# Rotary half-swap: a TensorE permutation matmul against four ScalarE copies of 32 partitions each

## The diff under test

The permutation matmul, its matrix `rm` and the step ROT are gone. The four ACT instructions that now copy a chunk out of PSUM each read 32 partitions and write the 32 partitions that are the other half of the head, so `qf` holds the swapped chunk. DVE reads the unswapped chunk from the projection's own PSUM bank for the cosine product, and `qf` for the sine product; the bank is released by the cosine product instead of by the ACT copy. The order of the other steps stays.

```diff
@@ make_plan
         if s == 0:
             chunk("QK", HALO, 4)
-            chunk("ROT", HALO, 4)
             chunk("V", HALO, 0)
...
         yield
-        chunk("ROT", s, 4)
         yield
 
     def a2(s):
         for c in range(4):
             chunk("QK", s, c)
-            if c > 0:
-                chunk("ROT", s, c - 1)
             yield ("pf" if (s == 0 and c == 1) else None)
-        chunk("ROT", s, 3)
         yield
         chunk("PU", s, 0)
@@ build_program
-        FREES = {..., "QK": "act_qkf", "ROT": "dve_sin", ...}
+        FREES = {..., "QK": "dve_cos", ...}
@@ tensor
-                    elif k == "ROT":
-                        n = 128 if s == HALO else W
-                        i = nth[("QK",) + st[1:]] % 2
-                        if fresh(seen, "rm", 16):
-                            e.wait_ge(sem("rm"), 16)
-                        e.wait_ge(sem("act_qkf"), nth[("QK",) + st[1:]])
-                        bank_free(st)
-                        e.matmul(bank(bankof[st], n), lhsT=rm[:, :], rhs=qf[i][:, 0:n], start=True,
-                                 stop=True).then_inc(sem("pe_rot"), 1)
@@ scalar
-                        e.activation(out=qf[i][:, 0:n], in_=bank(bankof[st], n), func=AF.Copy).then_inc(sem("act_qkf"), 1)
+                        src = bank(bankof[st], n)
+                        for r in range(0, 128, 32):
+                            e.activation(out=qf[i][r:r + 32, 0:n], in_=src[r ^ 32:(r ^ 32) + 32, :],
+                                         func=AF.Copy).then_inc(sem("act_qkf"), 1)
@@ vector
-                        e.wait_ge(sem("pe_rot"), nth[st])
+                        e.wait_ge(sem("act_qkf"), 4 * nth[st])
...
-                        e.tensor_tensor(out=tf[:, 0:n], in0=bank(bankof[st], n), in1=s_[:, 0:n],
+                        e.tensor_tensor(out=tf[:, 0:n], in0=bank(bankof[st], n), in1=c_[:, 0:n],
+                                        op=ALU.mult).then_inc(sem("dve_cos"), 1)
+                        e.tensor_tensor(out=qf[i][:, 0:n], in0=qf[i][:, 0:n], in1=s_[:, 0:n],
                                         op=ALU.mult).then_inc(sem("dve_sin"), 1)
-                        e.tensor_tensor(out=qf[i][:, 0:n], in0=qf[i][:, 0:n], in1=c_[:, 0:n],
-                                        op=ALU.mult).then_inc(sem("dve_cos"), 1)
```

More of the change, by code:

```diff
@@ L271, in build_program @@
     msk_d = din("masks", [128, 512])
-    idr_d = din("idr", [128, 256])
+    id_d = din("ident", [128, 128])
     out_c = nc.dram_tensor("out_c", [T, D], F32, kind="ExternalOutput").ap()
@@ L298, in build_program @@
         idb = sb("idb", [128, 128], BF16)
-        rm = sb("rm", [128, 128], F32)
         esink = sb("esink", [128, 8], F32)
@@ L345, in pair @@
             return ps[:, i * 512:(i + 2) * 512]
-        FREES = {"TR": "dve_hT", "V": "act_v", "QK": "act_qkf", "ROT": "dve_sin", "HP": "dve_hist", "PU": "act_pu",
+        FREES = {"TR": "dve_hT", "V": "act_v", "QK": "dve_cos", "HP": "dve_hist", "PU": "act_pu",
                  "PZ": "dve_spz", "PW": "dve_gp", "Z": "dve_sz", "S": "act_exp", "PV": "dve_go", "FT": "act_goT",
@@ L399, in _ @@
                 e.dma_start(out=cst[:, :], in_=cst_d[:, :]).then_inc(sem("cst"), 16)
-                e.dma_start(out=rm[:, :], in_=idr_d[:, 128:256]).then_inc(sem("rm"), 16)
-                e.dma_start(out=qf[0][:, 0:128], in_=idr_d[:, 0:128]).then_inc(sem("id"), 16)
+                e.dma_start(out=qf[0][:, 0:128], in_=id_d[:, :]).then_inc(sem("id"), 16)
                 e.dma_start(out=tf[:, 0:512], in_=msk_d[:, :]).then_inc(sem("msk"), 16)
@@ L416, in _ @@
                         if s > 0:
-                            e.wait_ge(sem("dve_rope"), nth[("ROT", s - 1, 3)])
+                            e.wait_ge(sem("dve_rope"), nth[("QK", s - 1, 3)])
                         c0 = 128 + s * W
@@ L474, in _ @@
                         else:
-                            e.wait_ge(sem("dve_rope"), nth[("ROT", HALO, 4)])
+                            e.wait_ge(sem("dve_rope"), nth[("QK", HALO, 4)])
                         e.tensor_tensor(out=pA[:, 1:n], in0=pu[:, 1:n], in1=pu[:, 0:n - 1],
@@ L583, in _ @@
                         t, g = st[2], st[3]
-                        if fresh(seen, "dve_rope", nth[("ROT", s, 3)]):
-                            e.wait_ge(sem("dve_rope"), nth[("ROT", s, 3)])
+                        if fresh(seen, "dve_rope", nth[("QK", s, 3)]):
+                            e.wait_ge(sem("dve_rope"), nth[("QK", s, 3)])
                         bank_free(st)
@@ L758, in _ @@
                 seen = {}
-                nsin = 0
                 e.wait_ge(sem("id"), 16)
@@ L780, in _ @@
                                         op=ALU.mult).then_inc(sem("dve_hT"), 1)
-                    elif k == "ROT":
+                    elif k == "QK":
                         n = 128 if s == HALO else W
-                        i = nth[("QK",) + st[1:]] % 2
+                        i = nth[st] % 2
                         c_, s_ = (csh, snh) if s == HALO else (cs, sn)
@@ L925, in _host_layout @@
     }
[L926 to L930, removed]
+    shared["ident"] = np.eye(128, dtype=f32)
     sidx, tidx = np.meshgrid(np.arange(128), np.arange(128), indexing="ij")
```

## The computation

```python
def apply_rope(t, cos, sin):            # t: (B,S,H,64)
    t1, t2 = jnp.split(t, 2, axis=-1)
    return jnp.concatenate([t1 * cos - t2 * sin, t2 * cos + t1 * sin], axis=-1)

def reference(x, ...):
    h = rms_norm(x, norm_gain[l])
    proj = h @ w_in[l]
    pool_u, pool_z, q, k, v, attn_z, gate_logits = jnp.split(proj, SPLIT_POINTS, axis=-1)
    pooled = causal_multiscale_pool(pool_u)
    pooled = einsum(pooled, pool_w[l]) * pool_scale[l]
    pool_branch = (pooled * silu(pool_z)) @ w_branch_pool[l]
    q, k = apply_rope(q, cos, sin), apply_rope(k, cos, sin)
    o = sliding_window_gqa_with_sinks(q, k, v, attn_sinks[l])      # window 128
    attn_branch = (o * silu(attn_z)) @ w_branch_attn[l]
    gates = sigmoid(gate_logits)
    merged = gates[0] * pool_branch + gates[1] * attn_branch
    return rms_norm(x + merged @ w_out[l], final_gain)
```

## Where the time went without the edit

| | |
|---|---|
| time, median of 3 runs | 504.22 us (502.33 to 504.63) |
| the profiled execution | 504.13 us, span of its slowest core 502.4 us |
| spans of the eight cores | 494.4 to 502.4 us |
| granted PE clock, mean of each core | 0.963 to 0.973 |
| busy in the span: PE | 429.8 us (86%), 2322 matmuls |
| PEld / DVE | 198.9 us (40%) / 246.7 us (49%) |
| ACT / POOL | 176.8 us (35%), 283 instructions / 141.9 us (28%) |
| chain that ended last, by engine | PE 66%, DMA 11%, DVE 7%, issue 6%, POOL 5%, ACT 4% |
| chain by line | projections L522 37%, arrival of w_in 8%, permutation matmul L564 3% |

### Its profile

One profiled execution on the slowest core, in us unless ns is written; L12 is line 12 of the kernel. 1 busy time (PEld: TensorE's weight loads), 2 busy tenths in 40 slices (PEclk: granted clock), 3 DMA queues, 4 the chain that ended last, 5 costly groups with the idle time before them and its releaser, 6 DMA issues.

```text
span 502.4 us, 7294 instructions; the slowest of 8 cores (494.4 to 502.4 us)
## 1 busy us (share of the span) xinstructions
PE 429.8 (86%) x2322; PEld 198.9 (40%) x2322; DVE 246.7 (49%) x351; ACT 176.8 (35%) x283; POOL 141.9 (28%) x202
## 2 busy tenths in 40 slices
PE   0096789879999998999999989999999888999750
PEld 0082244334444444443444445434444433444320
DVE  1041565857465644665666534673445545332232
ACT  2530644422374424233374225133424321312110
POOL 5200342431224422221346131122341612322121
PEclk9997889989999999999999999999999998999895
DMA  8999389999004000342050001430000004400042
GB/s 158 241 240 194 60 152 182 162 169 165 12 13 155 2 0 2 125 169 84 1 157 12 2 0 43 167 126 0 3 1 0 1 22 168 147 2 0 1 146 104
DMA packets 18773, 42.59 MB, mean 85 GB/s; under 512 B 1328, under 2 KB 7088, under 8 KB 18736
## 3 DMA queue, kind: packets, MB, share of 16 engines
q0 software_dynamic: 11824, 21.63, 22.1%
q1 hardware_dynamic: 6912, 20.49, 13.1%
HBM read 46.97 MB, written 8.39 MB: 110 GB/s over the span
## 4 chain that ended last, share of the span: by engine, by line
PE 66%; DMA 11%; DVE 7%; issue 6%; POOL 5%; ACT 4%; DVEq 0%; ACTq 0%; POOLq 0%; SPq 0%
PE ps L522 37%; DMA sb_w_in<-w_in_l 8%; PE ps L655 7%; PE ps L630 5%; PE ps L641 5%; PE ps L534 4%; PE ps L590 3%; PE ps L564 3%; DMA sb_ro<-x_c 1%; PE ps L606 1%; DMA out_c<-sb_ro 1%; POOL sb_pA L476 1%; DVE sb_ro L896 1%; POOL sb_mT L492 1%; DVE sb_sz L875 1%
## 5 line engine op out<-in xcount | busy, mean ns | idle before, releaser
L522 PE MATMUL ps<-sb_hT,sb_w_in 128*128 128x512 bf16 (+1 forms) x968 | 225.2, 383 | 3.6 <-DMA sb_w_in<-w_in_l 3.6
L522 PEld LDWEIGHTS ps<-sb_hT,sb_w_in 128*128 128x128 bf16 x968 | 93.3, 101 | 117.2 <-issue 24.3
L492 POOL TENSOR_TENSOR sb_mT<-sb_sg 128x512 bf16<-128x512 f32 x32 | 42.3, 1323 | 140.8 <-DVE sb_sg L889 140.8
L655 PE MATMUL ps<-sb_w_out,sb_mT 128*128 128x512 bf16 x256 | 61.9, 394 | 8.2 <-DVE sb_ro L896 4.3
L885 DVE SCALAR_TENSOR_TENSOR sb_sg<-sb_sg,ps 128x512 f32<-128x512 f32 x32 | 21.9, 684 | 50.0 <-PE ps L630 50.0
L740 ACT ACTIVATE sb_sg<-ps 128x512 f32<-128x512 f32 x32 | 19.1, 596 | 75.1 <-POOL sb_mT L492 61.6
L534 PE MATMUL ps<-sb_w_in,sb_hT 128*128 128x128 bf16 (+1 forms) x264 | 40.9, 301 | 4.2 <-DVE sb_hT L778 4.0
L859 DVE TENSOR_TENSOR sb_PT<-sb_PT,sb_msk 128x1024 bf16<-128x1024 bf16 x32 | 26.5, 827 | 34.5 <-ACT sb_PT L726 34.4
L753 ACT ACTIVATE sb_sg<-sb_ro 128x1024 bf16<-128x1024 f32 x16 | 16.9, 1057 | 70.3 <-DVE sb_ro L896 70.3
L655 PEld LDWEIGHTS ps<-sb_w_out,sb_mT 128*128 128x128 bf16 x256 | 25.1, 101 | 39.6 <-issue 15.7
L726 ACT ACTIVATE sb_PT<-ps 128x1024 bf16<-128x1024 f32 x32 | 32.7, 1020 | 13.2 <-PE ps L590 13.0
(11 more groups left out here) (71 smaller groups left out, 434.9 us busy)
## 6 DMA issues: line engine op xcount, KB each, us to landing
sb_ro<-x_c SPq DMA_DIRECT2D x20, 512.0 KB, 3.5
out_c<-sb_ro POOLq DMA_DIRECT2D x16, 512.0 KB, 3.0
sb_xa<-x_c SPq DMA_DIRECT2D x12, 512.0 KB, 7.0
sb_w_in<-w_in_l POOLq DMA_DIRECT2D x4, 1024.0 KB, 43.1
sb_w_in<-w_in_l POOLq DMA_DIRECT2D x2, 2048.0 KB, 38.8
sb_w_out<-w_out_l POOLq DMA_DIRECT2D x1, 2048.0 KB, 55.2
sb_cs<-cosT SPq DMA_DIRECT2D x4, 256.0 KB, 2.8
sb_sn<-sinT SPq DMA_DIRECT2D x4, 256.0 KB, 3.3
```

What stands on the lines that cost most here:

```text
L492: e.tensor_tensor(out=mT[:, st[2], :], in0=sg0[:, :], in1=sg1[:, :], op=ALU.add).then_inc(sem("pool_m"), 1)
L522: mm = e.matmul(bank(bankof[st], n), lhsT=w_in[:, kc, c0:c0 + 128], rhs=hT[s % 2][:, kc, 0:n], start=(kc == 0), stop=(kc == 7))
L655: mm = e.matmul(bank(y + half), lhsT=mT[:, kc, t * 128:(t + 1) * 128], rhs=w_out[:, kc, half * 512:(half + 1) * 512], start=(kc == 0), sto ...
```

## Timing with the edit

Run time went up by 3.3%.

| | before | changed |
|---|---|---|
| time, median of 4 runs | 504.43 us | 521.90 us (521.17 to 522.78) |
| ratio, with 95% interval | | 1.0333 (1.0256 to 1.0409), slower |
| spans of the eight cores | 494.4 to 502.4 us | 516.2 to 520.3 us |
| granted PE clock, mean of each core | 0.963 to 0.973 | 0.934 to 0.941 |
| PE waits for DVE's cosine product | none | 17.5 us |

The account below looks back on a forecast made before the run. The prediction took PE to bound the kernel (busy 86%, 66% of the chain of waits). Stage 0 at +1 us and stages 1 to 3 at -8.5 us together gave about -8 us: 495.5 us, range 488.5 to 503.

Parts of the forecast that it names:

- Four copies take 2.1 to 2.4 us, 33 us in all.: ACT's copies of each chunk: four instead of one, some 1.7 us more per chunk, 33 us more in all.
- q chunks follow each other on PE in 1.73 us: PE's q chunks in each stage: one every 1.73 us, faster than ACT now copies them.
- Stage 0 ends about 1 us later.: Stage 0: longer copies delay the pool copy and first pool matmul 1 to 2 us past 67.09; counted +1 us.
- Stages 1 to 3 save 4.3 us of permutations each and half a microsecond of waits.: PE in stages 1 to 3: five permutations of 0.86 us gone per stage, plus about half a microsecond of waits.
- PE reaches the pool matmul about 2 us too early.: Behind the last q chunk, stages 1 to 3: pool copy about 4 us later on ACT, PE waits about 2 us.
- counted at -2.8 us: Stages 1 to 3: net of saved permutations and waits against the pool matmul's wait, -2.8 us each, -8.5 together.
- DVE's work stays 2.1 us per chunk.: DVE's work on each chunk: unchanged by the change, at 2.1 us.
- The other side: ACT backlog holds up exponentials, v copies and bank releases, 3 us or more per stage; near 508 us; slower 0.08.
- the forecast of -8 us: Whole kernel: stage 0 at +1 us and stages 1 to 3 at -8.5 us together, about -8 us.
- the stall behind the copies: Pool matmul behind the last q chunk, stages 1 to 3: PE waits about 2 us for the late pool copy.

## Review

### Why the prediction was wrong

The main cause of the slowdown is ScalarE's (ACT's) time: a copy out of PSUM takes as long for 32 partitions (588 ns) as for 128 (590 ns), so the copies of the twenty full chunks went from 11.7 to 47.1 us, in the stretches where the q chunks are made. With one copy of 128 partitions put back in the changed kernel (which leaves out the half-swap) it took 503.4 us instead of 521.9 us; with four copies put into the kernel before, and nothing else, it went from 503.9 to 526.2 us.

Point by point:

- **"Four copies take 2.1 to 2.4 us, 33 us in all."** Right: four take 2.43 us, and the sum rose by 35.4 us. The Trainium skill, "ScalarE: Activation LUTs", section "What ACT_TABLE_LOAD costs", gives 186 ns plus 0.833 ns per column for such an instruction on 128 partitions; an estimate by it is 613 ns for 512 columns. The trace, with 590 ns on 128 partitions and 588 ns on 32, is close to it. But "q chunks follow each other on PE in 1.73 us" holds in stage 2 only between the last two: the others start 3.46 us apart, and ACT's copies, 2.43 us a chunk, could by their length keep up with those.
- **"Stage 0 ends about 1 us later."** Right: its first pool matmul came at 68.84 us instead of 67.09 us, and its first score matmul 1.6 us later. The saved permutations and the saved wait were lost there.
- **"Stages 1 to 3 save 4.3 us of permutations each and half a microsecond of waits."** This step failed. With the permutations taken away, DVE's order kept and one ACT copy per chunk, the kernel (without the half-swap) took 501.9 us, ratio 0.9941 (0.9903 to 0.9978): 3 us for twenty permutations of 0.86 us. In stage 2 the way from the k chunk to the first pool matmul took 27.33 us instead of 27.19 us, with five permutations less. PE's stream had been nearly without gaps there (1.3 us of waits in the last 18 us), but it was not alone: DVE had 12.7 us of work in the 18 us at the end of stage 2's q chunks, in a chain with ACT and POOL that also carries the residual, the square and the output of the tile before. Without the permutations PE waited 5.2 us there and got a granted clock of 0.86 for it. In the head, ahead of stage 0's q chunks, it reached the wait for the q weights sooner and waited 11.3 instead of 3.6 us.
- **"PE reaches the pool matmul about 2 us too early."** This step failed by more: in stage 2 PE idled 3.52 us at it and, one chunk ahead of it, 5.37 us for a PSUM bank. With it each of stages 1 to 3 was counted at -2.8 us; they came out at +2.9, +6.3 and +6.8 us. The backlog was counted as a queue of copies that starts as soon as PE delivers. But ACT and DVE work in order and hand each other work: DVE waits about 4 us (3.97 and 3.98 in the trace) for ACT's square of a residual and the four copies behind it, which makes the next residual add late, which makes ACT's next square late (4.47 us of idle time), behind which the next copies stand. ACT was busy 12.8 of 20 us in that stretch, and still it set the end, in turn with DVE.
- **"DVE's work stays 2.1 us per chunk."** True of the work and blind to its place. With the step of the permutation gone, DVE's three rotary instructions moved one round earlier, ahead of the residual add, where they wait for the copies. With that order put back and four copies the kernel took 515.1 us, so the order cost 6.8 us of the 17.5. By the traces this is all in stages 2 and 3 (4.6 and 4.8 us; stages 0 and 1 together were 2 us shorter with the new order). With one copy per chunk the same move changed the time by 1.5 us, within the noise.
- **The other side, "near 508 us", by bank releases and ACT's backlog.** The right direction at about a fifth of its size. With four copies the bank release as such is refuted: with the bank given back by the copy instead of by the cosine product the kernel took 522.7 us, and PE's wait only changed its releaser.
- **Not in the sum at all: PE's clock.** Behind idle times of 5.4 and 3.5 us eight matmuls took 3.1 to 3.3 us instead of 1.9. When useless matmuls were issued in those idle times, the clock stayed at 1.00 and stage 2 was 1.4 us shorter, and the 21 us of added PE work cost nothing. The whole kernel took 519.5 us, which the intervals don't tell from 521.9.

So the forecast of -8 us had two terms wrong: permutations counted at 13 us for stages 1 to 3 where all of them give 3 us, and the stall behind the copies counted at 2 us a stage, where the copies and DVE's new order together cost 20 us. DVE's new place in the order wasn't in the sum. The measured parts: permutations out, -3 us (one copy, old order); four copies, +13.2 us (501.9 to 515.1 us); DVE's new order, +6.8 us; together +17 us. The parts are not independent: the copies cost 13 to 22 us, depending on what stands beside them, and with four copies taking the permutations away gave 11.1 us (526.2 to 515.1 us), since PE no longer waited for each copy at the permutation. What the bank's later release costs with one copy per chunk was not tried over the whole kernel. There PE waits 8.5 us for the cosine product with DVE's old order and 3.7 us with its new one, and in stage 2 the way from the k chunk to the pool matmul takes 27.3 and 27.1 us, so in that stage the bank isn't what eats the permutations' time; for the other stages this stays open.

### What to carry to other kernels

Splitting an ACT instruction by partitions multiplies its time by the number of pieces (here four pieces of 588 ns for one of 590 ns), and an engine at 35% on average (41% after) can set the end of a 20 us stretch in which its work comes in a row, here in turn with DVE; look at the windows around the change, and at every engine's in-order neighbours there, not at the share of the span. A PE stream almost without gaps doesn't prove that PE sets the time: if DVE, ACT and POOL hand work to each other in a chain that takes as long (here about 27 us either way), work taken off PE comes back as a wait, and as a slower clock on top. When a step is taken out of a plan, what other engines did at that step moves too, and its new place has to be priced.

### What the runs showed of the hardware

- ACT copies of 32 partitions that move to other partitions take 588 ns, those that stay take 587 ns, and a 128-partition copy takes 590 ns, all for 512 float32 columns out of PSUM.
- Two 128-partition copies in a row took 1.06 us together, that is a second one every 0.46 us, but eight of 32 partitions took 4.88 us, 0.61 us each: these do not overlap. Staying in one's own partitions doesn't help (eight took 4.86 and 4.88 us). The Trainium skill, "ScalarE: Activation LUTs", section "What ACT_TABLE_LOAD costs", says that ACTIVATEs back to back overlap by about 93 ns. The copies of 128 partitions here do, by 0.13 us; those of 32 don't. Why was not tried.
- A float32 matmul of 128x512 is two records in the trace and takes 0.86 us of PE's stream at the full clock, as long as four bf16 ones (1.73 us for eight).
